# Boundaries between stages: squares by token chunk, a running sum ahead of the row sums, the second weight unit one block behind, the first result copied raw

## The diff under test

- `norm_sum`: the running sum is added to the last block's squares on VectorE, chunk by chunk, so that TensorE sums one tensor, in three matmuls (at `post1` three more for block 6, whose squares are not added by VectorE); the three chunks of squares, of sums and of the logarithm follow each other. The last block's copy to F1 comes after the root. The release of the weight buffer is at the end of the sums, on a small matmul.
- `first_two`: unit 1 runs one block behind unit 0 instead of three, the token sums ahead of the block's products, the spread after the sum's end.
- The first result goes raw to SBUF by ScalarE (`first_raw`) and is multiplied there by the root when that is known.
- GpSimd splits the third unit of an ffn ahead of clearing F1.

```diff
@@ gpsimd (the same for ffn1)
             single(U0["ffn0"])
             single(U0["ffn0"] + 1)
+            single(U0["ffn0"] + 2)
             pool.wait_ge(f1_dead, 1)
             pool.memset(F1[:, :, :], 0.0).then_inc(f1_zero, 1)
-            run(U0["ffn0"] + 2, 64)
+            single(U0["ffn0"] + 3)
+            run(U0["ffn0"] + 4, 62)
@@ first_two
-                lag = 3
+                lag = 3 if norm is None else 1
                 for step in range(KT + lag):
-                    if norm is not None and step == KT + lag - 1:
+                    if norm is not None and step < KT:
+                        token_sums(norm, step)
+                    if norm is not None and step == KT:
                         spread_root(norm)
...
                         mm = three(G(o + j), (u + j) % 2, k, 0, XHI[:, k, :], XLO[:, k, :], k == 0, k == KT - 1,
-                                   j == 1 and step == KT)
+                                   j == 1 and step == KT - 1)
                         if k == KT - 1:
                             mm.then_inc(group_ready, 1)
-                    if norm is not None and step < KT:
-                        token_sums(norm, step)
@@ tensor
-            def norm_sum(name, acc, sq):
-
-                o = G0[name]
+            def norm_sum(name, sq, before=None):
+
+                o, n = G0[name], POSTS.index(name)
                 free_wait(o, 0, 0)
-                pe.wait_ge(acc_ready, POSTS.index(name) + 1)
+                if before is not None:
+                    pe.wait_ge(sq_ready, squares_ready(name, KT - 2))
+                    for c in range(NC):
+                        mm = pe.matmul(G(o)[:, c, :], ones, before[:, chunk(c)], start=True, stop=False)
+                    mm.then_inc(sq_used, 1)
                 for c in range(NC):
-                    mm = pe.matmul(G(o)[:, c, :], ones, acc[:, chunk(c)], start=True, stop=False)
-                    if c == 0:
-                        mm.then_inc(unit_free, 1)
-                pe.wait_ge(sq_ready, squares_ready(name, KT - 1))
-                for c in range(NC):
-                    mm = pe.matmul(G(o)[:, c, :], ones, sq[:, chunk(c)], start=False, stop=True)
-                mm.then_inc(group_ready, 1)
+                    pe.wait_ge(acc_ready, NC * n + c + 1)
+                    mm = pe.matmul(G(o)[:, c, :], ones, sq[:, chunk(c)], start=before is None, stop=True)
+                    mm.then_inc(post_mean if c < NC - 1 else group_ready, 1)
+                pe.matmul(PS[:, 7, 0:1], ident, ones[:, 0:1], start=True, stop=True).then_inc(unit_free, 1)
...
-            norm_sum("post1", ACCX, SQX[1])
+            norm_sum("post1", SQX[1], SQX[0])
@@ scalar
+            def part_square(name, c, out, src):
+
+                sq = act.activation(out[:, c * TC:(c + 1) * TC], src, ACT.Square)
+                sq.then_inc(sq_part if c < NC - 1 else sq_ready, 1)
...
+            def post_root(name):
+
+                o, n = G0[name], POSTS.index(name)
+                for c in range(NC):
+                    if c < NC - 1:
+                        act.wait_ge(post_mean, (NC - 1) * n + c + 1)
+                    else:
+                        act.wait_ge(group_ready, o + 1)
+                    a = act.activation(RS[:, c * TC:(c + 1) * TC], G(o)[:, c, :], ACT.Ln, bias=EPSC[:, 0:1], scale=1.0 / D)
+                a.then_inc(group_free[o % 2], 1)
+                act.drain()
+                act.activation(RS[:, :], RS[:, :], ACT.Exp, scale=-0.5).then_inc(rs_ready, 1)
+
+            def last_copy(name):
+
+                o = G0[name] + GROUPS[name] - 1
+                act.activation(F1[:, KT - 1, :].rearrange("p (c t) -> p c t", c=NC), G(o), ACT.Copy).then_inc(group_free[o % 2], 1)
+
+            def first_raw(o, dst, scale=1.0):
+
+                act.wait_ge(group_ready, o + 1)
+                act.activation(dst, G(o), ACT.Copy, scale=scale).then_inc(group_free[o % 2], 1)
+
+            def pre_root(name, first):
...
                 act.activation(RQ[:, :], RQ[:, :], ACT.Exp, scale=-0.5).then_inc(pre_rt, 1)
+                first()
...
             evacuate_squares("out_m", "post0")
-            root("post0")
+            post_root("post0")
+            last_copy("out_m")
             high_squares("pre0", lambda k: GN[:, 0, 2, k:k + 1])
-            pre_root("pre0")
+            pre_root("pre0", lambda: first_raw(G0["ffn0"], SG[:, :, :]))
...
-            pre_root("pre1")
+            pre_root("pre1", lambda: first_raw(G0["q_a"], F1[:, 0, :].rearrange("p (c t) -> p c t", c=NC), 0.125))
@@ vector
+            def last_squares(name, acc, sq):
+
+                n = POSTS.index(name)
+                dve.drain()
+                for c in range(NC):
+                    cc = slice(c * TC, (c + 1) * TC)
+                    if c < NC - 1:
+                        dve.wait_ge(sq_part, (NC - 1) * n + c + 1)
+                    else:
+                        dve.wait_ge(sq_ready, squares_ready(name, KT - 1))
+                    dve.tensor_tensor(sq[1][:, cc], sq[1][:, cc], acc[:, cc], ALU.add).then_inc(acc_ready, 1)
...
+                        if last and l == 0 and m == KT - 1:
+                            for c in range(NC):
+                                f = F1[:, m, c * TC:(c + 1) * TC]
+                                w = dve.tensor_tensor(f, f, G(o)[:, c, :], ALU.add)
+                                w.then_inc(f_part if c < NC - 1 else group_free[o % 2], 1)
+                            continue
...
-                gate(o0, 0, 0)
+                dve.wait_ge(group_free[o0 % 2], o0 // 2 + 2)
+                dve.tensor_tensor(SG[:, :, :], SG[:, :, :], RS[:, :].rearrange("p (c t) -> p c t", c=NC), ALU.mult)
+                dve.drain().then_inc(sg_raw, 1)
                 scaled_gate(h0 + 1)
```

More of the change, by code:

```diff
@@ L366, in build @@
         acc_ready = sem("acc_ready")
+        f_part = sem("f_part")
+        sq_part = sem("sq_part")
+        post_mean = sem("post_mean")
         rt_ready = sem("rt_ready")
@@ L960, in low_plain @@
             dve.drain()
-        tb_mm = sem("tb_mm")
-        tb_cp = sem("tb_cp")
         tb_out = sem("tb_out")
@@ L1041, in table_sp @@
         def table_sp(sp):
-            sp.wait_ge(tb_cp, 1)
+            sp.wait_ge(g_copied, 2)
             sp.dma_start(TB, TBS[:, :]).then_inc(tb_out, 16)
@@ L1553, in store_y_pe @@
             turn(2)
-            pe.wait_ge(acc_ready, POSTS.index("post3") + 1)
+            pe.wait_ge(acc_ready, NC * POSTS.index("post3") + 1)
             pe.wait_ge(sq_ready, squares_ready("post3", KT - 1))
@@ L1740, in _ @@
             single(U0["ffn1"] + 1)
+            single(U0["ffn1"] + 2)
             pool.wait_ge(f1_dead, 2)
             pool.memset(F1[:, :, :], 0.0).then_inc(f1_zero, 1)
-            run(U0["ffn1"] + 2, 64)
+            single(U0["ffn1"] + 3)
+            run(U0["ffn1"] + 4, 62)
             store_y_pool(pool)
@@ L1969, in _ @@
             pe.transpose(PS[:, 7, 0:81], GROW[:, :], CST[0:81, C_ID:C_ID + 81]).then_inc(g_ready, 1)
-            pe.matmul(PS[0:DH, 6, 0:TBL], RB[:, :], OH[:, :], start=True, stop=True).then_inc(tb_mm, 1)
+            pe.matmul(PS[0:DH, 6, 0:TBL], RB[:, :], OH[:, :], start=True, stop=True).then_inc(g_ready, 1)
             for i in range(NT):
@@ L1973, in _ @@
                 if i == 3:
-                    pe.wait_ge(g_copied, 1)
-                    pe.wait_ge(tb_cp, 1)
+                    pe.wait_ge(g_copied, 2)
                 if i >= 4:
@@ L2000, in _ @@
             linear("out_m", 1)
-            norm_sum("post0", ACC, SQ[1])
+            norm_sum("post0", SQ[1])
             ffn("ffn0", 2, "pre0")
-            norm_sum("post1", ACCX, SQX[1])
+            norm_sum("post1", SQX[1], SQX[0])
             first_two(U0["q_a"], G0["q_a"], 3, "pre1")
@@ L2011, in _ @@
             linear("out_a", 5)
-            norm_sum("post2", ACC, SQ[1])
+            norm_sum("post2", SQ[1])
             ffn("ffn1", 6, "pre2")
@@ L2020, in squares @@
                 for k in range(KT):
+                    if squares_used(name, k - 2) > 0:
+                        act.wait_ge(sq_used, squares_used(name, k - 2))
+                    if name == "post1" and k == KT - 1:
+                        for c in range(NC):
+                            if c < NC - 1:
+                                act.wait_ge(f_part, c + 1)
+                            else:
+                                ready(k)
+                            part_square(name, c, sq[k % 2], src[:, k, c * TC:(c + 1) * TC])
+                        continue
                     if ready is not None:
                         ready(k)
-                    if squares_used(name, k - 2) > 0:
-                        act.wait_ge(sq_used, squares_used(name, k - 2))
                     act.activation(sq[k % 2][:, :], src[:, k, :], ACT.Square).then_inc(sq_ready, 1)
@@ L2027, in squares, with two @@
```

(64 more changed lines are left out.)

## The program it belongs to

```python
def _rmsnorm(x, g):
    y = x32 * lax.rsqrt(jnp.mean(x32 * x32, axis=-1, keepdims=True) + EPS) * g
def _swiglu(xn, w_in, w_out):
    gu = xn @ w_in
    return (jax.nn.silu(gu[..., :FFN_HIDDEN]) * gu[..., FFN_HIDDEN:]) @ w_out
...
        x = x + _rmsnorm(h, norm_g[layer, 1])          # h: the mixer's output projection
        h = _swiglu(_rmsnorm(x, norm_g[layer, 2]), ffn_w_in[layer], ffn_w_out[layer])
        x = x + _rmsnorm(h, norm_g[layer, 3])
```

## The kernel as it stood

| what | us |
|---|---|
| median of 3 runs | 3243.04 |
| the profiled execution, its time | 3242.51 |
| its span | 3240.7 |
| TensorE busy in it | 3053.6 (94%) |
| mean granted TensorE clock | 0.97 |
| boundary out_m to ffn0: end of the last product, to the next unit's first | 641.34 to 696.92 |
| boundary ffn0 to q_a, the same | 1506.35 to 1567.07 |
| boundary out_a to ffn1, the same | 2347.01 to 2402.93 |
| one block of one unit (9 matmuls) in the boundary: full clock; just after an idle TensorE | 1.57 to 1.83; 2.88 |
| token sums of one block; spread of the root, each half | 0.62 to 0.69; 0.69, 0.71 |
| ScalarE: 1152 columns (square, copy, Ln, Exp); 288 columns; table load | 1.12 to 1.22; 0.45 to 0.50; 1.28 |
| VectorE: 1152 columns (add; scale and multiply) | 1.36; 1.42 |
| VectorE's period for one block of the residual | 4.20 |
| GpSimd: high part, low part of a unit | 1.89, 2.35 |

### Its profile

The page is one execution under the profiler, slowest core; times in us unless marked ns, Lnnn a source line. Parts: engine busy times, 40 slices in busy tenths (PEclk is TensorE's granted clock), DMA queues, the critical chain, the costliest instruction groups (busy, mean ns, idle before and its releaser), DMA issues.

```text
span 3240.7 us, 44475 instructions
## 1 busy us (share of the span) xinstructions
PE 3053.6 (94%) x18063; PEld 2862.4 (88%) x18063; DVE 1300.1 (40%) x1616; ACT 698.8 (22%) x1195; POOL 951.0 (29%) x509
## 2 busy tenths in 40 slices
PE   6999898989999999997999978888989999999998
PEld 6989888979999999996899745666969999999998
DVE  4220174153333333336232467844153333333335
ACT  4111263230000000003111077734140000000003
POOL 2333101433333333332233322101433333333331
PEclk8999899999999999998999979999999999999999
DMA  4122313101111111110212311065101111111111
GB/s 155 45 75 69 91 46 125 40 26 46 39 45 39 45 39 45 39 42 30 91 54 83 108 66 40 1 226 216 47 27 41 44 39 45 39 45 39 45 39 66
DMA packets 217554, 200.93 MB, mean 62 GB/s; under 512 B 8369, under 2 KB 175694, under 8 KB 216930
## 3 DMA queue, kind: packets, MB, share of 16 engines
q1 hardware_dynamic: 182114, 147.93, 14.6%
q10 hardware_dynamic: 35328, 51.45, 4.5%
HBM read 166.30 MB, written 33.06 MB: 62 GB/s over the span
## 4 chain that ended last, share of the span: by engine, by line
PE 84%; DVE 7%; issue 3%; ACT 3%; ACTq 1%; DVEq 1%; DMA 0%; POOLq 0%; POOL 0%; SPq 0%
PE PS L1764 23%; PE PS L1768 23%; PE PS L1770 23%; PE PS L1900 2%; PE PS L1897 2%; PE PS L1901 2%; PE PS L1195 1%; PE PS L1149 1%; DVE XLO L2292 1%; DVE F L2303 1%; DVE F L2299 1%; DVE P L1415 1%; PE PS L1229 1%; PE PS L1179 1%; PE PS L539 1%
## 5 line engine op out<-in xcount | busy, mean ns | idle before, releaser
L1702 POOL TENSOR_TENSOR WHI<-WRAW,ZERO 128x1024 fp32r<-128x1024 f32 x197 | 373.7, 1897 | 1741.1 <-PE PS L1764 1556.7
L1764 PE MATMUL PS<-XHI,WHI 128*128 128x384 f32 x3288 | 760.8, 339 | 66.2 <-DVE XLO L2292 41.0
L1768 PE MATMUL PS<-XLO,WHI 128*128 128x384 f32 x3288 | 753.0, 337 | 0.0
L1770 PE MATMUL PS<-XHI,WLO 128*128 128x384 f32 x3288 | 752.1, 336 | 0.0
L1764 PEld LDWEIGHTS PS<-XHI,WHI 128*128 128x128 f32 x3288 | 589.2, 190 | 88.4 <-issue 49.6
L1768 PEld LDWEIGHTS PS<-XLO,WHI 128*128 128x128 f32 x3288 | 592.4, 190 | 0.0
L1770 PEld LDWEIGHTS PS<-XHI,WLO 128*128 128x128 f32 x3288 | 591.3, 189 | 0.0
L1704 POOL TENSOR_TENSOR WLO<-WRAW,WHI 128x1024 fp32r<-128x1024 f32 x197 | 489.4, 2484 | 30.4 <-issue 6.9
L2396 DVE TENSOR_TENSOR F<-F,PS 128x1152 f32<-128x1152 f32 x176 | 238.4, 1354 | 278.4 <-PE PS L1770 278.4
L2154 ACT ACTIVATE HHI<-HF 128x1152 fp32r<-128x1152 f32 x44 | 51.5, 1171 | 990.4 <-DVEq L2377 990.4
L1764 PE MATMUL PS<-HHI,WHI 128*128 128x384 f32 x1056 | 244.7, 340 | 5.3 <-DVE HLO L2379 5.3
(11 more groups left out here) (308 smaller groups left out, 2905.0 us busy)
## 6 DMA issues: line engine op xcount, KB each, us to landing
WRAW<-in_ffn_w_in_dram SPq DMA_DIRECT2D x88, 512.0 KB, 3.8
WRAW<-in_ffn_w_out_dram SPq DMA_DIRECT2D x44, 512.0 KB, 3.6
KC<-in_cache_k_dram SPq DMA_DIRECT2D x16, 1024.0 KB, 9.9
VC<-in_cache_v_dram SPq DMA_DIRECT2D x16, 1024.0 KB, 6.6
WRAW<-in_mlstm_w_in_dram SPq DMA_DIRECT2D x24, 512.0 KB, 3.9
xs_scratch<-F ACTq DMA_DIRECT2D x2, 4608.0 KB, 12.7
F<-xs_scratch ACTq DMA_DIRECT2D x2, 4608.0 KB, 13.7
WRAW<-in_kv_w_dram SPq DMA_DIRECT2D x16, 512.0 KB, 3.9
```

Source lines behind the costliest of these rows:

```text
L1702: pool.tensor_tensor(WHI[par][:, :, :], WRAW[par][:, :, :], bc(bc(ZERO[:, 0], KT), P), ALU.add)
L1764: mm = pe.matmul(out[:, c, :], wh, rhs_hi[:, chunk(c)], start=first, stop=False)
L1768: pe.matmul(out[:, c, :], wh, rhs_lo[:, chunk(c)], start=False, stop=False)
L1770: mm = pe.matmul(out[:, c, :], wl, rhs_hi[:, chunk(c)], start=False, stop=last)
```

## Measured

Faster: a run takes 0.74% less time than it did.

The changed kernel takes 3217.86 us (median of 8 runs, 3212.18 to 3231.03) against 3242.99 us of the kernel before (median of 8 runs beside them, 3238.47 to 3259.68): 25.1 us less. The ratio is 0.9926, with a 95% interval of 0.9911 to 0.9941. The profiled execution took 3215.13 us, its span is 3213.3 us where it was 3240.7, and TensorE is busy for 95% of it.

What follows compares the result with a forecast made beforehand. TensorE, 94% busy and waiting at three boundaries, was taken to bound the kernel, so time shortened there is whole-kernel time. Gains 2 x (0.7 + 7.7 - 0.5) + 5.0 + 7.8 = 28.6 us gave 3214.5 us, range 3206 to 3226.

Steps and rivals of the forecast that it cites:

- the heads: Last product to VectorE's first scaling at each boundary: 0.7 us gained behind out_m, 5.0 behind ffn0.
- The tail: End of last split to the next unit at each boundary: from 12.8 to 6.9 us, 5.9 gained.
- The low clock: After each boundary: TensorE no longer stops, so the first four triples avoid the low clock, 1.8 us gained.
- The head behind ffn0: Sums by chunk end near 1509.8, VectorE's scaling starts near 1514.0 instead of 1519.04: 5.0 us gained.
- its own terms, some 2 and 5.3 us: Head behind out_m: sums end some 2 us after the last product, then ScalarE's loads, Ln and Exp take 5.3.
- The fourth unit: At each ffn: split behind the clearing, it lands near 703, about when TensorE wants it; 0.5 us taken off.
- The way to a slower kernel: TensorE stays at low clock beside unit 1: 2.8 us more on 24 blocks, about 3281 us; chance of slower 0.03.

## Review

### Why the prediction was right in its main step and wrong in the heads

The main cause of the outcome is the tail of the three boundaries: the time from the end of the last residual block's split to the next stage's third weight unit fell from 12.8 to 13.0 us to 6.9, together 18.0 us, and TensorE's pause there, with the low clock behind it, vanished. With the tails alone put back, and the shorter sums kept, the kernel took 3238.67 us, 4.0 less than the kernel before: nearly all of the 25 us were lost.

**The tail, right.** The prediction added TensorE's own remaining work (rest of the sums, two blocks, the spread, one block, the spread) to 6.9 us; the three tails measure 6.90, 6.94 and 6.89. It saw that the third unit's weights would be split just then: behind out_m TensorE is through with the spread at 691.63, the split ends at 691.65 and the unit begins at 691.70. The third condition, the PSUM group, is met 2.6 us earlier, at 689.03, by the raw copy. Undoing any one of the three makes the tails longer. With unit 1 three blocks behind again they took 9.9 to 10.6 us and the kernel 3227.34 us (9.5 lost by the medians); with F1 cleared ahead of the third unit's split again the two tails in question took 14.2 us and the kernel 3235.99 (18.1 lost). With the first result left in PSUM they took 9.1 to 9.3 us; the kernel's 3225.26 us (7.4 lost by the medians) cannot be told from the changed kernel's time. These losses add up to more than the 21 us that putting back all the tails cost: the conditions overlap in time, and the last one decides.

**The low clock, right in kind and a little too large.** The prediction took off 1.8 us at each boundary, because TensorE no longer stops and so doesn't begin the third unit at the low clock. Behind the pause of 2.27 us at the first boundary the granted clock was 0.53 in the unit's first 2.9 us, nearly the lower level of 1.2 GHz, and triples of matmuls took 0.96 us; without it the clock is 1.00 (2.4 GHz) and they take 0.52. But the first triple takes 0.79 to 0.80 us at the full clock too, so from the unit's start to its seventh triple the gain is 1.53, 1.56 and 1.55 us.

**The head behind ffn0, right for where the scaling begins, in part by luck.** The prediction said that VectorE's first scaling would begin 5.0 us sooner, and it begins 7.71 us after the last product instead of 12.69. It let the sums end 3.45 us after the product and the scaling begin 4.2 us after that; these measure 4.47 and 3.24. The sums took longer, but ScalarE's first table load and two of its three logarithms ran beside them, and the two misses cancel.

**The step that failed: the heads, in which the scaling was to take 1.42 us as before.** Behind out_m and out_a the prediction gained 0.7 us each; its own terms, some 2 and 5.3 us, make 0.45. The scaling begins 1.01 us sooner behind out_m, as the first table load (643.25) runs beside the sums, which end only at 645.37. But the weight split, now released only at the sums' end, falls on the scaling: GpSimd works from 645.64 to 650.02, the scaling begins at 648.69 and takes 2.55 us. Up to the first addition this head went from 9.25 to 9.36 us behind out_m, from 9.55 to 9.35 behind out_a; behind ffn0 1.2 of the 5.0 us went back the same way. In all three heads the scaling ends 1.21 to 1.22 us after the split, so that it did most of its 1.42 us of work only behind it. With the release moved behind the first chunk's sum, all 24 scalings took 1.41 to 1.42 us, the head fell to 8.38 us, and the kernel stood at 3212.91 us by the median. In that run the split began at 643.21, behind the chunk additions (641.36 to 642.86), so the earlier release did not bring it beside these.

The page of the kernel before already pointed at the price: there VectorE's SG<-SG,RS took 2346 ns on average and HLO<-HF,HHI 3140, both of 128x1152 with all inputs in SBUF, and HF<-PS,SG, with one input in PSUM, 1358. The Trainium skill, "SBUF — State Buffer", section "Who interferes with whom", states: "A DVE instruction with two SBUF inputs contends with a GpSimd instruction that reads SBUF, not with one that only writes it". The traces agree on both halves: the scaling (F and the root, both in SBUF) took 2.55 us beside the split, and the multiplication at 692.39 took its usual 1.36 us beside the clearing, which only writes.

**The fourth unit, right in size by luck.** The prediction took off 0.5 us for the clearing that now stands ahead of its split; TensorE idles for 0.45 us and, from start to start, comes 0.61 us later. But the split was to land near 703 on the clock of the trace before, 703.7 on that of the changed kernel's trace, and TensorE would have wanted the unit there at 704.3. It ended at 704.85, as its first half took 2.95 us instead of 1.89 with a VectorE subtraction of two SBUF inputs beside it.

**The sum.** From the rows: heads 3.9, tails 18.0, low clock 4.6, less 1.2 for the fourth unit, 25.3 us of the 27.4 between the spans; the other 2.1 lie in the stretches outside the boundaries, and their cause stays open. Forecast were 28.6: the tails and the low clock at 23.2, which measure 22.6, the heads at 6.4, which measure 3.9, and 1.0 taken off for the fourth unit. So the heads' missing 2.5 us are most of the shift. The medians give 25.1, and with the spread of the runs (19 us) they cannot tell these sums apart. The way to a slower kernel, TensorE falling behind at the low clock with unit 1 so close, did not come: in the first boundary the second block's triples already take 0.52 us apart, and the mean clock over the eight blocks is 0.87 in both kernels.

### What to carry to other kernels

At a boundary between stages, list everything that the next stage's first instruction waits for (its own queue, the weights, the free PSUM bank) and bring all of the ends forward together; here undoing any one of three edits made the tails 2 to 7 us longer. When a release is moved to spare one instruction, look for the next instruction of the same engine that the released work will now fall on. A pause of TensorE can cost more than its length: here 2.3 us were followed by 1.5 us lost at the low clock, and 0.45 us by none, so closing it entirely pays beyond the wait itself.

### What the runs showed of the hardware that was not expected

A GpSimd weight split and a VectorE operation with two SBUF inputs slow each other: the scaling took 2.55 us instead of 1.42 beside a split, and a split's halves took 2.83 and 3.28 us instead of 1.89 and 2.35 when VectorE's multiplications ran beside them.

The mLSTM stage ran at mean granted clocks of 0.97 (kernel before), 0.99 (changed) and 0.92 (first result left in PSUM) in the stretch from 400 to 640 us, with nothing there edited. In the last of these the last residual split of the first boundary ended at 697.32 us and in the changed kernel at 684.80, so some 12 us of that execution came from ahead of the split. Differences of a few microseconds between two kernels here are better read from the stretch that the edit touches than from the medians.
